# Recurrent stage with TensorE taking x(b), gates(b-1), y(b), and weights split by halves with the low parts on GpSimd

**Profiler page.** The page is one execution under the profiler, slowest core; times in us unless marked ns, Lnnn a source line. Parts: engine busy times, 40 slices in busy tenths (PEclk is TensorE's granted clock), DMA queues, the critical chain, the costliest instruction groups (busy, mean ns, idle before and its releaser), DMA issues. The chain is left out here.

```text
span 2472.2 us, 31609 instructions
## 1 busy us (share of the span) xinstructions
PE 2065.9 (84%) x11244; PEld 1685.0 (68%) x11244; DVE 1808.9 (73%) x2076; ACT 1249.6 (51%) x1278; POOL 348.6 (14%) x139
## 2 busy tenths in 40 slices
PE   6667759999999999999459999398349989999992
PEld 2335359888999888999347777276238778777772
DVE  1587888877888877888246787534887888888884
ACT  1303245555555555555257667412146666667663
POOL 0010001112321112320000110100001111122120
PEclk9979769999999999999769999699669999999996
DMA  9342978877888877786411212021459999999995
GB/s 350 145 154 86 348 235 262 263 251 259 257 271 273 263 251 259 258 270 226 146 27 35 60 41 79 36 117 44 161 208 336 360 366 346 359 351 375 361 356 181
DMA packets 253183, 557.85 MB, mean 226 GB/s; under 512 B 12271, under 2 KB 165063, under 8 KB 228551
## 3 DMA queue, kind: packets, MB, share of 16 engines
q1 hardware_dynamic: 239783, 509.92, 58.1%
q0 software_dynamic: 13344, 47.19, 7.0%
HBM read 510.93 MB, written 46.14 MB: 225 GB/s over the span
## 5 line engine op out<-in xcount | busy, mean ns | idle before, releaser
L916 PE MATMUL moe_gu<-moe_x,moe_w_hi 128*128 128x320 f32 x2048 | 526.3, 342 | 0.9 <-DVE moe_x L1014 0.9
L1285 DVE TENSOR_TENSOR moe_w_lo<-raw,moe_w_hi 128x2048 fp32r<-128x2048 f32 x192 | 434.2, 2289 | 98.0 <-ACT moe_w_hi L1245 97.3
L1245 ACT ACTIVATE moe_w_hi<-raw 128x2048 fp32r<-128x2048 f32 x192 | 367.7, 1918 | 247.6 <-DMA raw<-in_moe_w_down 80.1
L1007 DVE TENSOR_TENSOR moe_w_lo<-raw,moe_w_hi 128x2048 fp32r<-128x2048 f32 x192 | 437.8, 2288 | 66.7 <-ACT moe_w_hi L961 66.7
L916 PE MATMUL moe_gu<-moe_x,moe_w_lo 128*128 128x160 f32 x2048 | 452.1, 241 | 0.0
L916 PEld LDWEIGHTS moe_gu<-moe_x,moe_w_lo 128*128 128x128 f32 x2048 | 379.6, 191 | 0.6
L961 ACT ACTIVATE moe_w_hi<-raw 128x2048 fp32r<-128x2048 f32 x192 | 364.6, 1908 | 18.2 <-PEq L107 18.2
L916 PEld LDWEIGHTS moe_gu<-moe_x,moe_w_hi 128*128 128x128 f32 x2048 | 368.1, 189 | 2.5 <-DVE moe_x L1014 1.1
L934 PE MATMUL moe_y_sum<-moe_w_hi,moe_h 128*128 128x512 f32 x512 | 201.5, 394 | 0.0
L878 POOL DMA_INDIRECT x_lat<-moe_y,index_t x16 | 89.2, 5573 | 664.1 <-DVE moe_y_ctx L1048 664.1
L988 ACT ACTIVATE moe_part<-moe_gu 128x320 f32<-128x320 f32 x128 | 56.2, 439 | 191.9 <-PE moe_gu L916 191.9
(11 more groups left out here) (266 smaller groups left out, 4026.0 us busy)
## 6 DMA issues: line engine op xcount, KB each, us to landing
raw<-in_moe_w_gate SPq DMA_DIRECT2D x128, 1024.0 KB, 7.0
raw<-in_moe_w_up SPq DMA_DIRECT2D x128, 1024.0 KB, 6.3
raw<-in_moe_w_down SPq DMA_DIRECT2D x128, 1024.0 KB, 7.4
raw<-in_mod_w SPq DMA_DIRECT2D x48, 1024.0 KB, 10.3
raw<-in_lru_w_in SPq DMA_DIRECT2D x8, 1024.0 KB, 9.7
x<-in_x POOLq DMA_DIRECT2D x8, 512.0 KB, 6.6
h_lat<-norm0b_h SPq DMA_DIRECT2D x8, 512.0 KB, 2.7
x_lat<-x SPq DMA_DIRECT2D x4, 1024.0 KB, 4.7
```

Source lines behind the costliest of these rows:

```text
L916: last = nc.tensor.matmul(out[:, 0:cols * slots], w[at][:, col:col + P], x[:, k, 0:cols, :], start=k == 0 and n == 0, stop=k == KC - 1 and ...
L1007: nc.vector.tensor_tensor(w_lo[s % PLACES][:], core.raw[(first + s) % RING][:], w_hi[s % PLACES][:].bitcast(F32), ALU.subtract).then_inc(c ...
L1245: nc.scalar.activation(w_hi[place][:], core.raw[(first + static(e, t) + LEAD) % RING][:], ACT.Copy)\
L1285: nc.vector.tensor_tensor(w_lo[place][:], core.raw[(first + static(e, t) + LEAD) % RING][:], w_hi[place][:].bitcast(F32), ALU.subtract).th ...
```

**Starting point.**

| | us |
|---|---|
| median of 3 runs (lowest, highest) | 2466.47 (2464.35, 2471.98) |
| the profiled execution, its span | 2473.75, 2472.2 |
| recurrent stage, first product of x to the last store issued | 1276.1 to 1588.2 |
| product of one x and of one y at the full clock | about 13.6 and 10.9 |
| ScalarE copy x_hi, 128x1280 | 1.27 |
| VectorE convolution of a block | 4.8 |

**Computes.**

```python
def rglru_gates(x, wa, ba, wx, bx, lam):
    b, n, w = x.shape
    xb = x.reshape(b, n, LRU_BLOCKS, LRU_BW)
    r = jax.nn.sigmoid((jnp.einsum('bnhi,hij->bnhj', xb, wa).reshape(b, n, w) + ba).astype(jnp.float32))
    i = jax.nn.sigmoid((jnp.einsum('bnhi,hij->bnhj', xb, wx).reshape(b, n, w) + bx).astype(jnp.float32))
    log_a = -LRU_C * r * jax.nn.softplus(-lam.astype(jnp.float32))
    a = jnp.exp(log_a)
    mult = jnp.sqrt(-jnp.expm1(2.0 * log_a))
    u = x.astype(jnp.float32) * i * mult
    return a, u

def rglru_mixer(h_lat, h_ctx, w_in, conv_w, conv_b, wa, ba, wx, bx, lam, w_out):
    def branches(h):
        z = h @ w_in
        y = jax.nn.gelu(z[..., :LRU_WIDTH])
        xr = centred_depthwise_conv(z[..., LRU_WIDTH:], conv_w, conv_b)
        return y, xr
...
    for d in range(2):
        a_c, u_c = rglru_gates(x_c, wa[d], ba[d], wx[d], bx[d], lam[d])
        a_l, u_l = rglru_gates(x_l, wa[d], ba[d], wx[d], bx[d], lam[d])
        if d == 1:
            a_c, u_c, a_l, u_l = (jnp.flip(t, axis=1) for t in (a_c, u_c, a_l, u_l))
        hc = linear_scan(a_c, u_c, zero)
        hl = linear_scan(a_l, u_l, hc[:, -1])
...
    o_l = (out_l.astype(h_lat.dtype) * y_l) @ w_out
```

**Modification.** The order on TensorE becomes x(b), gates(b-1), y(b). The second buffer of w_hi goes; each half of the high weights is written when the half before it has been used. The low weights move from VectorE to GpSimd, in two halves, except the very first half. On GpSimd the program order is: low x half of b+1, low y half of b+1, then the wait for the scans of block b, its addition, multiplication and store. x and y get two buffers, the loops are written out, the gates are taken in the order 2, 3, 1, 0, and VectorE takes the convolution of b before the inputs and scans of b-1.

```diff
@@ -1462,12 +1462,11 @@
...
-        w_hi = [sb(f"w_hi{i}", [P, CHUNK], F32R) for i in range(2)]
-        w_lo = sb("w_lo", [P, CHUNK], F32R)
+        w_hi, w_lo = sb("w_hi", [P, CHUNK], F32R), sb("w_lo", [P, CHUNK], F32R)
...
+        x = [sb(f"x{i}", [P, TOK]) for i in range(2)]
...
+        GATE_ORDER = (2, 3, 1, 0)
...
-                lat = slice(0, N_LAT)
-                with nc.gpsimd.Fori(0, KC) as b:
+                def weights_lo(b, cols, done):
+                    nc.gpsimd.tensor_tensor(w_lo[:, cols], core.raw[(first + b) % RING][:, cols], w_hi[:, cols].bitcast(F32),
+                                            ALU.subtract).then_inc(done, 1)
+
+                pool.wait_ge(hi_done, 2)
+                weights_lo(0, y_half, core.chunk_done)
+                for b in range(KC):
+                    if b + 1 < KC:
+                        pool.wait_ge(hi_done, 2 * b + 3)
+                        weights_lo(b + 1, x_half, lo_done)
+                        pool.wait_ge(hi_done, 2 * b + 4)
+                        weights_lo(b + 1, y_half, core.chunk_done)
                     pool.wait_ge(step, b * STEPS + STEPS)
                     nc.gpsimd.tensor_tensor(r[0][:, lat], r[0][:, lat], r[1][:, lat], ALU.add).then_inc(summed, 1)
                     pool.wait_ge(summed, b + 1)
                     pool.wait_ge(y_done, b + 1)
-                    nc.gpsimd.tensor_tensor(r[1][:, lat], r[0][:, lat], y[:], ALU.mult).then_inc(o_ready, 1)
+                    nc.gpsimd.tensor_tensor(q[0][:, lat], r[0][:, lat], y[b % 2][:], ALU.mult).then_inc(o_ready, 1)
                     pool.wait_ge(o_ready, b + 1)
-                    pool.dma_start(core.o_lru.rearrange("(b p) t -> p b t", p=P)[:, ds(b, 1), :],
-                                   r[1][:, 0:N_LAT].unsqueeze(1)).then_inc(stored, 16)
+                    pool.dma_start(core.o_lru[b * P:(b + 1) * P, :], q[0][:, lat]).then_inc(stored, 16)
                 pool.wait_ge(stored, 16 * KC)
...
-                for e, i in blocks(nc.tensor):
-                    b = e * unroll + i
-                    w = (w_hi[i % 2], w_lo)
-
...
+                def product(out, of, segs):
+                    w = (w_hi, w_lo)
...
+                    return last
+
+                def gate_products(b):
                     pe.wait_ge(gw_done, b + 1)
                     pe.wait_ge(x_split, b + 1)
-                    for g in range(4):
+                    for j, g in enumerate(GATE_ORDER):
                         for n, (at, size) in enumerate(segments):
-                            wait(pe, g_done, b * 12 + (3 * g + n - 2))
+                            wait(pe, g_done, b * 12 + (3 * j + n - 2))
...
                             last.then_inc(gates, 1)
 
+                for b in range(KC):
+                    if b == 0:
+                        pe.wait_ge(first_lo_done, 1)
+                    else:
+                        pe.wait_ge(lo_done, b)
+                    wait(pe, conv, b * CONV)
+                    product(x_sum, half, segments).then_inc(x_ready, 1)
+                    if b > 0:
+                        gate_products(b - 1)
+                    chunk_done(core, pe, first + b)
+                    wait(pe, y_done, b)
+                    product(y_sum, 0, segments[:2]).then_inc(y_ready, 1)
+                gate_products(KC - 1)
...
+                def weights_hi(b, cols):
+                    landed(core, act, first + b)
+                    nc.scalar.activation(w_hi[:, cols], core.raw[(first + b) % RING][:, cols], ACT.Copy).then_inc(hi_done, 1)
...
+                def tap(b):
+                    act.wait_ge(x_ready, b + 1)
+                    wait(act, step, (b - 2) * STEPS + 2 if b >= 2 else 0)
+                    nc.scalar.activation(x[b % 2][:], x_sum[:, 0:TOK], ACT.Identity, scale=par(b, 2), bias=par(b, 4))\
+                      .then_inc(first_tap, 1)
...
+                def sigmoids(b):
+                    for j, g in enumerate(GATE_ORDER):
+                        out = (r[0], r[1], gi[0], gi[1])[g]
+                        if g >= 2:
+                            wait(act, step, (b - 1) * STEPS + (9, 12)[g - 2] if b else 0)
+                        else:
+                            wait(act, (o_ready, summed)[g], b)
+                        for n, (at, size) in enumerate(segments):
+                            act.wait_ge(gates, b * 12 + (3 * j + n + 1))
+                            nc.scalar.activation(out[:, at:at + size], g_sum[n][:, 0:size], ACT.Sigmoid, bias=par(b, 5 + g))\
+                               .then_inc(g_done, 1)
...
+                def split_x(b):
                     act.wait_ge(conv, b * CONV + CONV)
-                    nc.scalar.activation(x_hi[:], x[:], ACT.Copy).then_inc(x_hi_done, 1)
+                    wait(act, gates, b * 12)
+                    nc.scalar.activation(x_hi[:], x[b % 2][:], ACT.Copy).then_inc(x_hi_done, 1)
...
+                def exponents(b):
+                    act.wait_ge(g_done, b * 12 + 12)
...
+                def gelu(b):
...
+                weights_hi(0, x_half)
+                weights_hi(0, y_half)
+                for b in range(KC):
+                    tap(b)
+                    if b + 1 < KC:
+                        weights_hi(b + 1, x_half)
+                    if b > 0:
+                        sigmoids(b - 1)
+                    split_x(b)
+                    gate_weights_hi(b)
+                    if b > 0:
+                        exponents(b - 1)
+                        square_roots(b - 1)
+                    gelu(b)
+                    if b + 1 < KC:
+                        weights_hi(b + 1, y_half)
+                sigmoids(KC - 1)
+                exponents(KC - 1)
+                square_roots(KC - 1)
...
+                def powers_of_decay(b):
+                    wait(dve, stored, b * 16)
...
-                for e, i in blocks(nc.vector):
-                    b = e * unroll + i
-                    par = params[i % 2]
-                    wait(dve, roots, e * (2 * unroll) + 2 * (i - 1))
-                    nc.vector.tensor_copy(par[:, 0:LRU_COLS], core.vec[:, ds(b * LRU_COLS + V_LRU, LRU_COLS)]).then_inc(par_set, 1)
-                    nc.vector.tensor_copy(par[:, LRU_COLS:LRU_COLS + 4], decay[:, ds(b * 4, 4)]).then_inc(par_set, 1)
-                    dve.wait_ge(hi_done, b + 1)
-                    wait(dve, y_ready, b)
-                    nc.vector.tensor_tensor(w_lo[:], core.raw[i][:], w_hi[i % 2][:].bitcast(F32), ALU.subtract)\
-                      .then_inc(core.chunk_done, 1)
-                    if has_before(e, i):
-                        states(*before(e, i))
-
...
-                    gate_weights_lo(e, i)
-                    dve.wait_ge(x_hi_done, b + 1)
-                    nc.vector.tensor_tensor(x_lo[:], x[:], x_hi[:].bitcast(F32), ALU.subtract).then_inc(x_split, 1)
-                states(KC // unroll - 1, unroll - 1)
+                dve.wait_ge(hi_done, 1)
+                nc.vector.tensor_tensor(w_lo[:, x_half], core.raw[first % RING][:, x_half], w_hi[:, x_half].bitcast(F32),
+                                        ALU.subtract).then_inc(first_lo_done, 1)
+                for b in range(KC):
+                    convolution(b)
+                    if b > 0:
+                        inputs(b - 1)
+                    split_x(b)
+                    gate_weights_lo(b)
+                    if b > 0:
+                        powers_of_decay(b - 1)
+                        scans(b - 1)
+                inputs(KC - 1)
+                powers_of_decay(KC - 1)
+                scans(KC - 1)
```

More of the change, by code:

```diff
@@ L1460, in _, with load_lru_chunk @@
                                             gain.to_broadcast([P, len(WINDOWS), 2, 2 * P]), ALU.mult).then_inc(weights_ready, 1)
-def load_lru_chunk(core, sp, first, e, i):
+def load_lru_chunk(core, sp, first, b):
     w_in = core.io["lru_w_in"][0].rearrange("(k p) (s b m) -> p s k b m", p=P, s=2, m=P)
-    sp.wait_ge(core.chunk_done, e * RING + (first + i + 1))
-    sp.dma_start(core.raw[(first + i) % RING][:].rearrange("p (s k b m) -> p s k b m", s=2, k=KC, b=1),
-                 w_in[:, :, :, ds(e * RING + i, 1), :]).then_inc(core.raw_landed[(first + i) % RING], 16)
+    load_chunk(core, sp, first + b, w_in[:, :, :, b:b + 1, :],
+               lambda place: place[:].rearrange("p (s k b m) -> p s k b m", s=2, k=KC, b=1))
 def load_out_chunk(core, sp, first, c):
@@ L1488, in lru_stage @@
     half = KC * P
-    unroll = RING
     segments = ((0, BANK), (BANK, BANK), (N_LAT, N_CTX))
+    y_half, x_half = slice(0, half), slice(half, 2 * half)
+    lat, ctx = slice(0, N_LAT), slice(N_LAT, TOK)
     with ExitStack() as st:
@@ L1493, in sb @@
             return st.enter_context(nc.sbuf_tensor(f"lru_{n}", shape, dt))
-        w_hi = [sb(f"w_hi{i}", [P, CHUNK], F32R) for i in range(2)]
-        w_lo = sb("w_lo", [P, CHUNK], F32R)
+        w_hi, w_lo = sb("w_hi", [P, CHUNK], F32R), sb("w_lo", [P, CHUNK], F32R)
```

(148 more changed lines are left out.)

**Outcome.** Run time went up by 5.3%.

The changed kernel takes 2600.51 us (median of 4 runs, 2595.38 to 2603.07) against 2469.22 us for the kernel before in the same comparison. The ratio is 1.0528, 95% interval [1.0497, 1.0559]: slower by 131 us. The profiled execution took 2600.0 us, its span is 2598.3 us.

The account below looks back on a forecast made before the run. A loop through GpSimd's program order was to set a period of about 57 us, against 35.4 before. 118 + 15 - 2 gave +131 us, so 2598 us, 8 times in 10 between 2578 and 2618; slower by over 0.3%: 0.96.

Parts of the forecast that it names:

- The prediction's loop: Through GpSimd's program order: low x half of b+1 waits behind scans of b-1, these behind gates(b-1); period about 57 us.
- From x ready to the end of the scans: First part of one turn: tap, half of w_hi, sigmoids through last scan, with x_hi and gw_hi between; about 31.2 us.
- GpSimd's addition, multiplication, store and one low half: On GpSimd after the scans: 6.2 us for addition, multiplication and store issue, estimated 2.4 for the subtraction, reaching 39.9.
- x from idle: On TensorE, last part of a turn: x(b+1) takes 16.7 us, as the first block's product did.
- Only six periods: Block 1 follows block 0 early, after 24.5 us; then 6 x 57 puts the last x at 366, where it was 248.
- The tail: Last sigmoids wait for GpSimd's work on block 6; last scan ends some 57 us after last x, 15 more than before.
- The start: Only half the weights are split ahead of x(0), which gains 2 us.
- The sum: 118 + 15 - 2 = +131 us, nothing hidden, since the output stage needs the last block.
- The way to the other side: GpSimd's order does not hold x(b+1) back; TensorE's 33 us set the period, about 2450 us; no separate chance given.

**Why the prediction was right.**

**The main cause, and it is shown.** The kernel became slower by 131 us because GpSimd's program order closed a loop. The low x half of block b+1, which TensorE needs for x(b+1), stood on GpSimd behind its wait for the scans of block b-1; these need the gates of b-1, which TensorE now takes behind x(b). The period of a block went from 35.4 to 56.6 us, with TensorE idle for 18 us before each of six x products. With GpSimd's two low halves moved ahead of that wait, and nothing else, the kernel took 2474.1 us against 2600.5 changed and 2469.9 before. With all the subtractions back on VectorE it took 2474.8 us, so it is not GpSimd's slower subtraction that costs, and TensorE's new order, which stood in both, costs some 4 us and not 131. With GpSimd's multiplication made twice, 2.34 us more behind the wait, it took 2617.3 us and the six periods grew by 2.3 us in the mean.

**The prediction's loop, term by term.** From x ready to the end of the scans it had 31.2 us; the trace has 30.9 (1544.00 to 1574.91). For GpSimd's addition, multiplication, store and one low half it had about 8.6, from its own two operations and the store issue; it is 8.1 (1574.91 to 1583.04), the wait before the store being 0.30 where it was 0.66. For x from idle it had 16.7, the length of the first block's product; it is 16.2 (1583.04 to 1599.29). That is a turn of 55.3 us. In the longer turns the same three are 32.3, 8.1 and 16.9, together 57.3 (taps at 1486.67 and 1544.00): every turn has a stop of 2.7 us in the gates, but behind it TensorE's granted clock was 0.66 from 1491 to 1496 in this turn, where it was 1.00 from 1549 to 1554 in the short one, and the scans end 1.4 us later. Why it fell in some turns only stays open. The period was said to be 57 and is 56.6 in the mean. The prediction's own terms add up to 31.1, 39.7 and 56.4 us, a little less than the 31.2, 39.9 and 57 it wrote; it had no term for the slower gates.

**Only six periods.** The prediction let block 1 follow block 0 after 24.5 us, and only the six blocks behind it go through the loop. Measured 24.66.

**The tail: the size right, the reason only in part.** The prediction said 57 us from the last x to the last scan, 15 more than before, because the last sigmoids would wait for GpSimd's work on block 6. It gave no working for the 57. The trace of the changed kernel has 57.3, and ScalarE's rows show two waits for GpSimd and one for the scans:

```profile
1686.65 1.63 ACT L1619 ACTIVATE lru_i<-lru_g_sum,vec 128x512 f32<-128x512 f32 x3 [2.73 <-DVE lru_r L1716]
1690.27 1.63 ACT L1619 ACTIVATE lru_r<-lru_g_sum,vec 128x512 f32<-128x512 f32 x3 [1.99 <-POOL lru_r L1548]
1693.85 1.63 ACT L1619 ACTIVATE lru_r<-lru_g_sum,vec 128x512 f32<-128x512 f32 x3 [1.96 <-POOL lru_q L1551]
```

They are 6.7 us in all, 4.0 of them for GpSimd. The larger part of the 15.8 us is something else: in the new order the sigmoids, exponentials and roots of block 6 stand on ScalarE between the last tap and the last sigmoids. The table load of the last sigmoids starts 14.0 us after the last tap before the change (1540.63) and 24.4 us after it now (1656.63):

```profile
1554.66 1.28 ACT L1630 ACT_TABLE_LOAD   x1 [0.30 <-PE lru_g_sum L1598]
```

```profile
1681.00 1.28 ACT L1619 ACT_TABLE_LOAD   x1
```

With GpSimd's low halves moved ahead of its wait, the tail is 57.3 us too.

**The start.** The gain of 2 us for splitting only half the weights ahead of x(0) is there: from the last write of t_hi to the first matmul it was 5.8 us (1270.24 to 1276.08) and is 3.9 (1272.92 to 1276.8). The stage ahead of it ended 2.7 us later in this trace, which hides it.

**The sum.** The forecast was +118 to the last x, +15 for the tail and -2 at the start, +131 us. The trace has +116.2, +15.8 and -0.2 at the first tap, and the run times differ by 131.3. That the total came out to within 1 us is luck, as the parts are off by up to 2 us each and in both directions; that it lies in this region is the loop.

**What was missed.** The way to the other side was priced wrongly. The prediction said that if GpSimd's order held nothing back, TensorE's 33 us would set the period and the time would be 2450 us. That case was built, with GpSimd's low halves ahead of its wait, and it takes 2474 us. The prediction gave no working for the 2450; its own terms (24.5 us to block 1, six periods of 33, 15 more in the tail, 2 less at the start) give about 2454. The term that was too small is the period, 35.5 us in the mean where it had 33. TensorE cannot run its gates without a stop in the new order: ScalarE takes the tap, half of the high weights and a table load before the first sigmoid, and TensorE waits 2.7 us until that sigmoid has emptied a place for the next gate's sum in PSUM:

```profile
1460.32 0.50 PE L1579 MATMUL lru_g_sum<-lru_x_hi,lru_gw_hi 128*128 128x512 f32 x1 [2.72 <-ACT lru_i L1623]
```

So gates, y and x are 10.1 + 10.9 + 13.7 = 34.7 us. Three of the six periods are 36.2 us; TensorE's granted clock over them is 0.95, and 1.00 over the others. The mean of 35.5 is the 35.4 of the kernel before.

The deeper pipeline also pays more at its end than it saves at its start: between the first two taps 24.7 us instead of 33.3, from the first tap to the last 237.4 instead of 247.8, and then 57.3 instead of 41.5 in the tail. That is 5.4 us more, less the 2 at the start. So the order x(b), gates(b-1), y(b), built without the loop, came out no faster than the kernel before: ratio 1.0015, 95% interval [0.9995, 1.0035], and with the low halves on VectorE 1.0025, interval [1.0008, 1.0043].

**One engine, one stream.** The Trainium skill, "Trainium Architecture — The Big Picture", section "Inside one NeuronCore", says that each engine has its own instruction stream and that the engines synchronize only through semaphores. The trace agrees: in the changed kernel the high half that the subtraction needs was ready at 1546.36, and GpSimd, idle for 45.58 us until 1574.99, did not take it, since another wait stood ahead of it in its stream.

**What to carry to other kernels.**

Before work is moved to an idle engine, write down what stands ahead of it in that engine's program and what each wait there depends on; if the chain comes back to the consumer of the moved work, its whole length is the new period, however idle the engine is (GpSimd was busy 18% of the six turns, 59.6 of 339 us). Count the deeper pipeline's tail as well: with 8 blocks, a tail longer by 15.8 us ate more than the 2 us of the earlier start and the 10.4 of the shorter way to the last tap gave. To test such a reading, move the waits alone, and add a known cost inside the suspected loop: it must come back once for each turn.

**What the runs showed of the hardware.**

**GpSimd and VectorE block each other outright in some pairs of operations.** In the kernel in which GpSimd takes its low halves ahead of its wait for the scans, a low half on GpSimd met VectorE's product of two arrays in SBUF and then its scan:

```profile
1482.24 1.47 DVE L1710 TENSOR_TENSOR lru_i<-lru_i,lru_q 128x1280 f32<-128x1280 f32 x1
1483.74 2.77 DVE L1715 TENSOR_TENSOR_SCAN lru_r<-lru_a,lru_i 128x256 f32<-128x256 f32 x1
```

```profile
1482.21 3.75 POOL L1536 TENSOR_TENSOR lru_w_lo<-raw,lru_w_hi 128x1024 fp32r<-128x1024 f32 x1 [19.85 <-ACT lru_w_hi L1601]
```

GpSimd's operation takes 2.35 at its shortest in this trace and 3.75 here, 1.40 more, about the product's length; the same scan takes 0.69 where GpSimd is idle and 2.77 here, and it ends 0.55 after GpSimd's operation does (1485.96), so it had made hardly any way before. It cost nothing in that kernel, as VectorE had 3.2 us to spare before the next tap. The Trainium skill, "SBUF — State Buffer", section "SBUF: two separate sides", says that VectorE operations with two SBUF inputs and GpSimd operations share a port pair, that the one that starts first gets it for the whole instruction and that the other waits. These rows agree in that one engine waits for the other outright. They do not agree on who goes first, as far as their start times tell: GpSimd's operation starts 0.03 us ahead of the product, and it is the product that keeps its length, here and in the five like places before and behind it.

**The clock after an idle stretch.** The windows of one turn in the changed kernel, in us: busy time and count of PE, PEld, DVE, ACT and POOL, then the granted TensorE clock, DMA share and GB/s.

```profile
1565.00:1583.00 18.00, 0.00 (x0) 0.00 (x0) 9.30 (x7) 5.19 (x5) 7.62 (x5) 0.56 0.18 74
1583.00:1588.00 5.00, 4.96 (x12) 3.96 (x13) 0.00 (x0) 0.00 (x0) 2.31 (x1) 0.53 0.33 71
1588.00:1599.00 11.00, 11.00 (x61) 9.54 (x60) 0.00 (x0) 0.00 (x0) 0.00 (x0) 1.00 0.15 63
```

After 18 us without a matmul, x starts at about half the full clock (the 1.2 GHz level) for 5 us, and only 12 matmuls fit where about 22 would at full clock. From the first matmul of x to the next tap this turn has 16.2 us, a longer one 16.9, and the kernel with GpSimd's low halves moved ahead 13.9 (1476.67 to 1490.62). So some 2.3 to 2.9 of the 21 us by which the period grew are the clock's, given back by itself once the wait was gone.
